# Sparse attention of the prompt: scores formed twice, the row weight inside the exponent

## The diff under test

For the selected and window branches the first pass (scores with queries on partitions) only gives the row maximum m and the row sum s. Per group of eight heads the kernel forms c = -m - log(s / gate), splits it into three bf16 parts, turns those on TensorE and lays them out as 24 rows. Then, per key block, the scores are formed a second time with keys on partitions (all four heads of a key/value group in one matmul of 512 columns); a bf16 matmul with a matrix of ones adds c, and for the diagonal block a bf16 matmul adds the mask. The exponential of that is the weighted probability, already with keys on partitions, and feeds the values. Scaling, transposes and copies of the two branches go. The compressed branch keeps them. The order is planned by groups: the second half of a group runs between the pairs of the next one. The turn is now two prompt steps for each sample step from the start. Removed lines are left out in the longer parts.

```diff
@@ -109,6 +108,7 @@
     put("own_head", np.concatenate([own_sb, own_g, own_g], axis=1))
     put("pick_seq", i[:, None] % 32 // 4 == np.arange(8))
     put("pick_head", (i[:, None] % 32 // 8 == np.arange(16) % 4) & (i[:, None] % 4 == np.arange(16) // 4))
+    put("own_shift", (i[:, None] % 8 == np.arange(8)) & (i[:, None] < 24))
     q = np.arange(4)[None, :, None] * P + i[:, None, None]
     put("cmp_neg", np.where((np.arange(16)[None, None, :] + 1) * 32 - 1 <= q, 0.0, NEG))
     return c
...
@@ -758,6 +761,8 @@
                     n = rows(t)
                     dve.tensor_scalar(e_rg[0:n, t, :], e_rg[0:n, t, :], 1.0, None, ALU.add)
                     link(dve.tensor_scalar(self.gates[0:n, t, :], self.gates[0:n, t, :], 1.0, None, ALU.add))
+                    if t < 4:
+                        dve.tensor_scalar(self.inv_gates[:, t, :], self.gates[:, t, :], 1.0e30, None, ALU.min)
                     dve.reciprocal(self.gates[0:n, t, :], self.gates[0:n, t, :])
                     link(dve.reciprocal(e_rg[0:n, t, :], e_rg[0:n, t, :]))
                     link(dve.tensor_tensor(pj[0:n, t, R_G:R_G + 256], pj[0:n, t, R_G:R_G + 256], e_rg[0:n, t, :],
@@ -1264,10 +1269,9 @@
 
         def in_turn(eng, name):
             a, b = prompt[name](eng), sample[name](eng)
-            step, live = 0, [a, b]
+            live = [a, b]
             while live:
-                turn = [a, b] if step < VALUES_FROM else [a, a, b]
-                step += 1
+                turn = [a, a, b]
                 for g in turn:
                     if g in live and next(g, live) is live:
                         live.remove(g)
@@ -1303,218 +1307,258 @@
 
 
         pj = self.proj
...
+        qk_done, nmax_ready, exp_done = (self.sem(s) for s in ("ns_qk", "ns_negmax", "ns_exp"))
+        w_ready, ln_ready, c_ready, c_turned, spread = (
+            self.sem(s) for s in ("ns_weighted_sum", "ns_log_sum", "ns_shift", "ns_shift_turned", "ns_shift_spread"))
+        st_done, p_ready, pv_done, o_read = (self.sem(s) for s in ("ns_turned_qk", "ns_probs", "ns_pv", "ns_o_read"))
+        b_qk, b_shifted, b_exp, b_norm, b_turned, b_copied, b_pv = (
+            self.sem(s) for s in ("nc_qk", "nc_shifted", "nc_exp", "nc_normed", "nc_turned", "nc_copied", "nc_pv"))
+        prob = [[self.xt[:, (2 * x + g) * 512:(2 * x + g + 1) * 512] for g in range(2)] for x in range(2)]
+        b_prob, b_turn = pj[:, 0, SB_K:SB_K + P], pj[:, 2, SB_K:SB_K + P]
+        shift = [[pj[0:24, 2 * x + g, SB_K + P:SB_K + P + 256].bitcast(BF16) for g in range(2)] for x in range(2)]
+        parts = pj[:, 1, 640:652].bitcast(BF16)
+        rest = pj[:, 1, 656:664]
+        nmax, rsum = ([self.small[:, c0 + 8 * x:c0 + 8 * x + 8] for x in range(2)] for c0 in (0, 16))
+        wsum, lsum, neg = (self.small[:, c0:c0 + 8] for c0 in (56, 64, 72))
+        max8, rsum8, wgt = (self.small[:, c0:c0 + 8] for c0 in (80, 88, 96))
         own_gates = self.gates[:].rearrange("p t (h c) -> p t h c", c=3)
+        inv_gates = self.inv_gates[:].rearrange("p t (h c) -> p t h c", c=3)
 
         turns = (3, 2, 1, 0)
...
+        groups = [(qt, br) for qt in turns for br in (1, 2)]
+        G = len(groups)
+        k_first = [sum(qt + 1 for qt, _ in groups[:n]) for n in range(G + 1)]
+        first_half = lambda n: [("cmp", n // 2)] * (n % 2 == 0) + [("pair", 4 * n + r) for r in range(4)]
+        second_half = lambda n: ([("cmp_out", n // 2)] * (n % 2 == 0) + [("sum", n), ("shift", n), ("spread", n)]
+                                 + [("block", n, kb) for kb in range(groups[n][0] + 1)])
+        units = first_half(0)
+        for n in range(G):
+            a, b = first_half(n + 1) if n + 1 < G else [], second_half(n)
+            at = ([((x + 0.5) / len(a), z) for x, z in enumerate(a)]
+                  + [((x + 1.0) / (len(b) + 0.5), z) for x, z in enumerate(b)])
+            units += [z for _, z in sorted(at, key=lambda y: y[0])]
+        units += [("end",)]
+        bank = lambda g: self.ps[:, g, :]
+        turned_bank = lambda g: self.ps[:, 2 + g, :]
+
+        def pe_steps(pe):
+            pending = []
+
+            def cmp_scores(i):
+                qt = turns[i]
+                if i >= 1:
+                    pe.wait_ge(exp_done, 16 * i)
+                s = bank(0)
                 mask = self.cmp_neg_b[:, qt * 16:qt * 16 + 16].unsqueeze(1).broadcast_to([P, 8, 16])
                 pe.matmul(s[:, 0:P], self.ident_b[:], mask, start=True, stop=True, skip_group_check=True)
                 for q in range(4):
                     ins = pe.matmul(s[:, 0:P].rearrange("p (g r n) -> p r g n", g=2, r=4)[:, q],
                                     self.tt[:, T_NQ + q, qt * P:(qt + 1) * P], self.k_diag, start=False,
                                     stop=True, skip_group_check=True)
...
+                ins.then_inc(b_qk, 1)
+
+            def scores(u):
+                qt, br = groups[u // 4]
+                r, nk = u % 4, (qt + 1) * P
+                if u >= 1:
+                    pe.wait_ge(exp_done, 2 * u)
+                if u % 8 == 0:
+                    pe.wait_ge(b_shifted, u // 8 + 1)
+                for g in range(2):
+                    pe.matmul(bank(g)[:, nk - P:nk], self.ident_b[:], self.nsa_neg_b[:], start=True, stop=True,
+                              skip_group_check=True)
+                for g in range(2):
+                    p = slice(g * HD, (g + 1) * HD)
+                    pe.matmul(bank(g)[:, 0:nk], self.tt[p, T_NQ + r, qt * P:(qt + 1) * P],
+                              self.tt[p, (T_SK, T_WK)[br - 1], 0:nk], start=False, stop=True, skip_group_check=True
+                              ).then_inc(qk_done, 1)
+
+            def turn_shift(n):
+                pe.wait_ge(c_ready, n + 1)
+                if n >= 1:
+                    pe.wait_ge(p_ready, 2 * k_first[n])
+                if n % 2 == 0:
+                    pe.wait_ge(b_copied, n // 2 + 1)
+                pe.matmul(turned_bank(0)[0:24, 0:P], parts, self.ident_b[:], start=True, stop=True, skip_group_check=True
+                          ).then_inc(c_turned, 1)
+
+            def turned_scores(n, kb):
+                qt, br = groups[n]
+                k = k_first[n] + kb
+                pe.wait_ge(spread, n + 1)
+                if k >= 1:
+                    pe.wait_ge(p_ready, 2 * k)
+                if kb == qt:
+                    for g in range(2):
+                        pe.matmul(turned_bank(g).rearrange("p (r q) -> p r q", r=4), self.nsa_neg_b[:],
+                                  self.ident_b[:].unsqueeze(1).broadcast_to([P, 4, P]), start=True, stop=True,
+                                  skip_group_check=True)
+                for g in range(2):
+                    pe.matmul(turned_bank(g), self.ones_b[0:24, :], shift[n % 2][g], start=(kb != qt), stop=True,
+                              skip_group_check=True)
+                for g in range(2):
+                    p = slice(g * HD, (g + 1) * HD)
+                    pe.matmul(turned_bank(g).rearrange("p (r q) -> p r q", r=4),
+                              self.tt[p, (T_SK, T_WK)[br - 1], kb * P:(kb + 1) * P],
+                              self.tt[p, T_NQ:T_NQ + 4, qt * P:(qt + 1) * P], start=False, stop=True,
+                              skip_group_check=True).then_inc(st_done, 1)
+
+            def values(n, kb):
+                br = groups[n][1]
+                k = k_first[n] + kb
+                pe.wait_ge(p_ready, 2 * k + 2)
+                for g in range(2):
+                    v0 = (S_V, W_V)[br - 1] + g * HD
+                    ins = pe.matmul(self.ps[g * HD:(g + 1) * HD, 5, :], pj[:, kb, v0:v0 + HD], prob[k % 2][g], start=False,
+                                    stop=True, skip_group_check=True)
+                ins.then_inc(pv_done, 1)
+
+            def turn_cmp(i):
+                pe.wait_ge(b_norm, i + 1)
+                if i >= 1:
+                    pe.wait_ge(p_ready, 2 * k_first[2 * i])
+                pe.transpose(turned_bank(0)[:, 0:P], b_prob, self.c("ident")).then_inc(b_turned, 1)
+
+            def cmp_values(i):
+                pe.wait_ge(b_copied, i + 1)
+                if i >= 1:
+                    pe.wait_ge(o_read, i)
                 for q in range(4):
...
+                    ins = pe.matmul(self.ps[:, 5, q * P:(q + 1) * P], self.v_diag[:, q * P:(q + 1) * P], b_turn,
                                     start=(q == 0), stop=True, skip_group_check=True)
...
+                ins.then_inc(b_pv, 1)
+
+            for kind, *at in units:
+                late = list(pending)
+                pending.clear()
+                if kind == "cmp":
+                    cmp_scores(*at)
+                if kind == "pair":
+                    scores(*at)
+                if kind == "block":
+                    turned_scores(*at)
+                    pending.append((values, at))
+                for do, of in late:
+                    do(*of)
+                if kind == "cmp_out":
```

(171 more changed lines are left out.)

26 lines of the change are left out of this document (removed).

## The computation

```python
p2 = softmax(where(m2, q @ kg * scale, NEG)); o_slc = p2 @ vg      # selected blocks
p  = softmax(where(m,  q @ k  * scale, NEG)); o_win = p @ v        # window
o_nsa = sum(o_nsa3 * n_g[..., None], axis=-2)                      # gates over cmp, slc, win
```

## The kernel as it stood

| | |
|---|---|
| device time, median of 3 (lowest to highest) | 1895.54 us (1895.12 to 1901.56) |
| the profiled execution's own time | 1895.75 us |
| its span | 1894.0 us |
| TensorE busy | 1732.8 us (91%), 9202 instructions |
| VectorE busy | 897.5 us (47%) |
| ScalarE busy | 517.2 us (27%) |
| GpSimd busy | 550.8 us (29%) |
| granted TensorE clock, mean | 0.943 |

### One profiled run, no edit

One profiled execution on the slowest core, in us unless ns is written; L12 is line 12 of the kernel. 1 busy time (PEld: TensorE's weight loads), 2 busy tenths in 40 slices (PEclk: granted clock), 3 DMA queues, 4 the chain that ended last, 5 costly groups with the idle time before them and its releaser, 6 DMA issues. The chain is left out here.

```text
span 1894.0 us, 24981 instructions
## 1 busy us (share of the span) xinstructions
PE 1732.8 (91%) x9202; PEld 1387.4 (73%) x9202; DVE 897.5 (47%) x1721; ACT 517.2 (27%) x1309; POOL 550.8 (29%) x750
## 2 busy tenths in 40 slices
PE   6899987879889999999989998787889899999998
PEld 5788764445678888888877887544547788888887
DVE  4248256763454434344324555568535444444433
ACT  2112243546422111111111223354562221111102
POOL 0466111532031222222316371026212222121313
PEclk7999986989899999999999999788898999999999
DMA  6651041445422222222246212226372122222223
GB/s 213 223 178 45 1 126 56 167 146 202 133 89 74 73 78 89 89 89 89 89 148 231 90 45 55 72 89 217 128 244 69 50 84 89 89 89 89 89 89 134
DMA packets 107961, 210.25 MB, mean 111 GB/s; under 512 B 28160, under 2 KB 37168, under 8 KB 103360
## 3 DMA queue, kind: packets, MB, share of 16 engines
q1 hardware_dynamic: 92976, 141.52, 22.2%
q0 software_dynamic: 13824, 67.12, 10.2%
q10 hardware_dynamic: 1040, 0.00, 0.0%
HBM read 199.93 MB, written 17.06 MB: 115 GB/s over the span
## 5 line engine op out<-in xcount | busy, mean ns | idle before, releaser
L550 PE MATMUL ps<-xt,ring 128*128 128x260 f32 x1536 | 353.2, 390 | 8.8 <-DVE xt L708 8.8
L550 PEld LDWEIGHTS ps<-xt,ring 128*128 128x128 f32 x1536 | 293.9, 194 | 55.2 <-issue 9.9
L2206 ACT ACTIVATE tt<-ps 128x260 f32<-128x260 f32 x108 | 41.8, 387 | 355.4 <-PE ps L2102 236.2
L2206 ACT ACTIVATE scr<-ps 128x260 f32<-128x260 f32 x108 | 41.8, 387 | 352.9 <-PE ps L2102 227.4
L644 ACT ACTIVATE tt<-ps 128x520 f32<-128x520 f32 x48 | 28.9, 603 | 311.2 <-PE ps L550 311.2
L728 DVE TENSOR_REDUCE big<-tt 128x128 f32<-128x1024 f32 x32 | 61.0, 1933 | 104.2 <-POOL tt L789 55.7
L1509 DVE TENSOR_REDUCE small<-ps 128x1 f32<-128x512 f32 (+3 forms) x128 | 56.8, 485 | 87.4 <-PE ps L1353 87.3
L2148 POOL TENSOR_TENSOR x_fm<-x_fm,scr 128x260 f32<-128x260 f32 x60 | 50.7, 845 | 157.8 <-DVE scr L2361 54.1
L2148 POOL TENSOR_TENSOR x_fm<-x_fm,tt 128x260 f32<-128x260 f32 x58 | 47.9, 827 | 164.4 <-DVE tt L2361 71.2
L1368 PEld LDWEIGHTS ps<-cst,xt 128*128 128x128 f32 x328 | 39.0, 153 | 75.8 <-ACT xt L1431 48.2
L1368 PE MATMUL ps<-cst,xt 128*128 128x128 f32 x328 | 65.6, 314 | 29.6 <-ACT xt L1431 21.2
(11 more groups left out here) (431 smaller groups left out, 3565.7 us busy)
## 6 DMA issues: line engine op xcount, KB each, us to landing
ring<-in_w_up SPq DMA_DIRECT2D x16, 2048.0 KB, 8.2
ring<-in_w_down SPq DMA_DIRECT2D x16, 2048.0 KB, 7.8
ring<-in_w_in SPq DMA_DIRECT2D x15, 2048.0 KB, 8.8
ring<-in_state_win_k SPq DMA_DIRECT2D x2, 2048.0 KB, 8.3
ring<-in_state_win_v SPq DMA_DIRECT2D x2, 2048.0 KB, 9.9
ring<-in_w_out SPq DMA_DIRECT2D x4, 1024.0 KB, 6.4
ring<-in_w_out SPq DMA_DIRECT2D x8, 512.0 KB, 9.2
out_s_win_k<-in_state_win_k SPq DMA_DIRECT2D x2, 2044.0 KB
```

Source lines behind the costliest of these rows:

```text
L550: ins = pe.matmul(self.ps[:, 2 * (u % 2) + half, 0:H], w[:, k, f * P:(f + 1) * P], self.xtv[:, k, half * H:(half + 1) * H], start=(k == 0) ...
L2206: act.activation(tmp(u, j), bank(u, 0), ACT.Copy).then_inc(done, 1)
```

## Timing with the edit

Run time went up by 4.5%.

The changed kernel takes 1985.01 us (median of 4, 1980.02 to 1986.73) against 1897.41 us for the kernel before beside it (1895.12 to 1901.56). The ratio is 1.0453, with a 95% interval of 1.0433 to 1.0473: 4.5% slower, where 0.7% faster was forecast. The profiled execution took 1980.02 us with a span of 1975.6 us, 81.6 us above the span before.

A forecast was written before the change was run, and what follows sets the result against it. The sparse stage was taken as near TensorE's work plus waits. Per layer, 13 us less idle time against 6 us more TensorE work nets 7 us, twice: 14 us, giving 1882 us, range 1860 to 1903.

The forecast's parts named there:

- That TensorE bounds the stage: Sparse stage, once per layer: TensorE is the fullest engine, 154.6 of 190 us in the second layer, so its work nearly sets the time.
- The waits, put at 20 to 30 us per layer: Sparse stage before the change: its length is near TensorE's work plus some 20 to 30 us of waits per layer.
- TensorE's work grows by 6 us per layer: Sparse stage: added matmuls of about 25 + 13 + 1 us, less 33 us removed, give about 6 us more per layer.
- the 32.7 us credited for the 164 transposes: Sparse stage, per layer: removing the 164 transposes was to take 32.7 us off TensorE.
- The second scores, priced at 25 us: Sparse stage, per layer: 40 added score matmuls of 512 columns at 0.62 us each, 25 us in all.
- The 13 us for shift and mask matmuls: Sparse stage, per layer: 40 shift and 16 mask matmuls in bf16, at an estimated 0.23 us each, 13 us.
- Idle time falls by 13 us per layer: Sparse stage, TensorE: the chain from sum to copy leaves every pair of heads, remaining once per eight; about 13 us less idle.
- the 7 us per layer that were to be gained: Sparse stage: the idle time saved less TensorE's added work, a net gain of 7 us per layer, twice.
- a granted clock of 0.78 in one stretch: Sparse stage before, 400 to 420 us: TensorE idle for 5.8 of 20 us and its clock granted only 0.78.
- The other side that was named: Sparse stage: VectorE's sample work sets TensorE's waits, so they stay; 6 us per layer and shift steps give 1908 us; slower 0.19.
- The logarithm brings no gap: Sparse stage, ScalarE: logarithms cause no gap between exponentials; one of 0.44 us already stands directly there.

## Review

### Why the prediction was wrong

**The cause.** The kernel lost 4.5% (1985.0 against 1897.4 us) because the sparse stage was already near TensorE's limit, and the change gave TensorE more work there, put a longer chain of small steps across three engines between its matmuls, and merged the prompt with the sample's program in an order that no longer balances. Two of these came off one after another. Balanced turns (one prompt step to one sample step for 19 turns, then two to one) took 29 us off, to 1955.7 us. From there, replacing the sum, logarithm, split, turn and spread of the shift by a constant took another 28 us off, to 1927.7 us (their waits and their time on VectorE together). That is 57 of the 88 us lost. The remaining 30 us can be read in the first stage of that kernel, which in its profiled execution (9 us above the median) is 22.0 us longer than before: about 13 us are TensorE's work (busy time times granted clock), 8 us busy time lost to the lower clock, and 1 us idle time. That this work is the second forming of the scores was tested only with the chain in place: with balanced turns, leaving those matmuls out took 33 us off, from 1955.7 to 1922.5 us. This removes more than the change had added, for TensorE then has less work than before (128.6 against 135.5 us in the first stage). No run takes off all three, and the parts do not simply add: with the new turns the second scores were worth 28 us and the chain 35.

**That TensorE bounds the stage: right, and it was the argument against the change.** TensorE was busy 154.0 of 184.9 us of the first stage before. ScalarE, which the change relieves from 103.6 to 72.8 us there, was not the fullest engine, and its relief does not show in the time. The waits, put at 20 to 30 us per layer, were 30.9 us there.

**TensorE's work grows by 6 us per layer: the term that was mis-sized.** It grew by 14.2 us in the first layer, by busy time times granted clock (135.5 to 149.7). The step that failed here is the 32.7 us credited for the 164 transposes. That busy time holds part of the stage at the half clock and the modelled end of every matmul. Where the granted clock was 1.00 (342 to 352 us in the trace before), the weight loads of four transposes begin 0.50 us ahead of those that follow, so 164 transposes are about 20 us, an estimate:

```profile
344.47 0.42 PEld L1368 LDWEIGHTS ps<-cst,xt 128*128 128x128 f32 x4 [0.39 <-issue]
...
344.97 0.42 PEld L1625 LDWEIGHTS ps<-cst,ring 128*128 128x128 f32 x4
```

The second scores, priced at 25 us, were too dear by the same way of pricing, which hid a part of the error: leaving them out with balanced turns took 19 us (147.8 to 128.6). The 13 us for shift and mask matmuls were near: two of them begin 0.53 us ahead of the next group in the trace after, or 15 us for 56. So priced, the work grows by about 19 + 15 + 1 - 20 = 15 us, close to the 14.2 us measured.

**Idle time falls by 13 us per layer: the wrong way, and the largest miss.** It rose by 13.3 us in the first layer, from 30.9 to 44.2 us. That is 26 of the 49 us between the 7 us per layer that were to be gained and the 41.9 us that were lost. The argument was that the chain of waits now stands once per eight heads instead of once per pair, with other work between. But the chain became longer: the logarithm alone took 0.20 us, and 5.3 us passed from its start to the first matmul with the shift. Each step sits in the fixed order of its engine behind row maxima, copies and the sample's work. The order of the merge counts as much as the chain: the stage's idle time was 37.9 us with balanced turns, 38.5 us with the new turns and a constant shift, and 32.2 us with balanced turns and a constant shift, about that of before (one execution each). So even with both taken off the waits were only back where they had been, not 13 us lower. In the first layer the 11.5 us of waits for ScalarE's scaling did go, but in their place TensorE waited 7.4 us for the steps of the shift, 7.2 us for the scaled probabilities of the compressed branch, 7.0 us for gathers and 5.9 us for exponentials.

**The clock was left out of the sum.** The prediction named a granted clock of 0.78 in one stretch before and gave it no term. In the first stage TensorE's mean granted clock fell from 0.88 to 0.82, and 14.4 us more of its busy time were lost to it. With balanced turns TensorE once waited 4.92 us for the split of the shift; its granted clock was 1.00 in the 9.4 us before that wait and 0.50 in the 9.6 us behind it, and a pair of second scores there spanned 2.08 us. With the constant shift the same pair, behind a wait of 1.15 us, ran at 1.00 and spanned 1.13 us. So this wait was paid twice, once as idle time and once as slow matmuls behind it. The Trainium skill, page "TensorE: Matmul & The Clock Gate", section "What's actually happening", says that TensorE's clock has two states, 1.2 and 2.4 GHz, and that idling brings back the slower; these two spans agree, and so do the granted clocks of 1.00 and 0.50.

**The turn was not judged at all.** The prediction named the merged turns as what orders the work and then priced only instructions. In the new order the sample's key steps ended at 434.8 us instead of 392.9 and its values began 56 us later (489.6 us, before 433.1). Their gathers then had too little left to hide behind: TensorE waited 6.24 us for one after the prompt had run out, and the next stage began at 535.2 us. The same turns put into the kernel before, with no other change, cost 69 us (1969.4 us); in the changed kernel, whose prompt has more steps, their share is the 29 us above.

**The other side that was named had the right direction.** It said that VectorE's and the sample's work set the waits, that the waits stay and that the added steps come on top, for 1908 us. It missed that the waits would grow, that the clock would fall with them, and that the work was 14 us per layer and not 6.

**The logarithm brings no gap: right.** It took 0.20 us directly behind an exponential.

### What to carry to other kernels

Price removed work by the distance between starts at full clock, not by a group's busy time: busy time also holds half-clock stretches and overlapping ends. Where two programs are merged step by step, a change in the number or size of one program's steps re-times the other's loads, so look for which program ends the stage and re-balance before judging the arithmetic. A chain of tiny operations over several engines, each with a fixed order of steps, cost its wait here and then the lower clock behind it, so look at how often the chain changes engines and what stands before it on each, not only at how long its operations take.

### What the runs showed of the hardware that was not expected

With balanced turns one cast of 128x8 elements on VectorE, in the split of the shift, took 2.56 us (411.15 to 413.71 us); the same cast takes 0.17 us in the changed kernel. GpSimd was filling tiles at that time, from 409.26 us for 3.52 us and from 412.72 us for 0.97 us, and the cast ended within 0.02 us of the end of the second fill, while a subtraction of the same size just before it took 0.15 us inside the first fill (timeline, balanced turns):

```profile
409.26 3.52 POOL L1979 MEMSET tt<- 128x4096 f32 x1
...
410.97 0.15 DVE L1545 TENSOR_TENSOR small<-small 128x8 f32<-128x8 f32 x1
411.15 2.56 DVE L1548 CAST big<-small 128x8 bf16<-128x8 f32 x1
412.72 0.97 POOL L1981 MEMSET scr<- 128x1024 f32 x1
```

The Trainium skill, page "SBUF — State Buffer", section "Who interferes with whom", says that a cast on VectorE can contend with GpSimd for a port pair that one of them holds for its whole instruction. This timeline agrees; no run moved the fills to prove it. The same happened beside the same fills in the second layer (2.55 us), and once beside a GpSimd product (1.26 us). TensorE waited for the longer two, 4.92 and 4.91 us, so a part of the 28 us that the constant shift brings with balanced turns is probably this meeting, which no run took apart; in the changed kernel, where every such cast took 0.17 us, the constant shift brought 35 us without it.

The order also changes the length of other VectorE instructions: the sample's product of 128x512 elements took 0.68 us each time in the first layer of the changed kernel, and a median of 1.44 us, at most 3.27, with balanced turns. The longest (369.64 to 372.91 us) has a GpSimd product of 2.35 us within its time.

Two f32 matmuls on 64 partitions each (four instructions of 512 columns) span 1.06 us from start to start at full clock. One f32 matmul on 128 partitions and 260 columns, two instructions, has 2 x 230 ns of busy time (353 us for 1536 instructions), so one of 512 columns would take about 0.46 us x 512/260 = 0.91 us, an estimate. The pair of half-height matmuls thus takes not much more than one full-height matmul of the same columns, and far less than two (1.82 us).
